# Loading x and its first weights block by block behind waits, with idle products on TensorE, in a two-layer trunk

**Profile.** How to read it: one execution, slowest core, us unless ns; L and a number is a source line. 1 busy time by engine, 2 the same in 40 slices (tenths; PEclk the granted TensorE clock), 3 DMA queues, 4 the chain that set the end, 5 groups by cost and what they waited for, 6 DMA issues and landing times.

```text
span 2164.0 us, 26694 instructions
## 1 busy us (share of the span) xinstructions
PE 2148.1 (99%) x11132; PEld 1822.9 (84%) x11132; DVE 1511.4 (70%) x1804; ACT 1007.4 (47%) x1151; POOL 15.9 (1%) x18
## 2 busy tenths in 40 slices
PE   7999999999999999999999999999999999999999
PEld 6888888888888888888887887888888888888887
DVE  4665566877777778777756646678777777777776
ACT  5765545444434434434456655454344444344342
POOL 0010000000000000000001000000000000000000
PEclk9999999999999999999999999999999999999999
DMA  6654455555555555555554544555555555555553
GB/s 207 202 165 155 136 181 183 185 189 198 182 188 194 184 187 194 175 194 195 191 172 156 175 149 144 179 185 185 187 184 201 184 195 185 186 194 189 182 194 136
DMA packets 293708, 391.90 MB, mean 181 GB/s; under 512 B 10944, under 2 KB 200180, under 8 KB 293588
## 3 DMA queue, kind: packets, MB, share of 16 engines
q1 hardware_dynamic: 293332, 390.00, 54.5%
q0 software_dynamic: 256, 0.20, 0.1%
HBM read 388.07 MB, written 2.10 MB: 180 GB/s over the span
## 4 chain that ended last, share of the span: by engine, by line
PE 99%; DMA 0%; ACT 0%; DVE 0%; SPq 0%; issue 0%; ACTq 0%
PE G L1365 15%; PE X L1365 15%; PE G L1306 13%; PE G L1308 12%; PE G L1307 12%; PE X L1366 8%; PE G L1366 8%; PE X L1306 4%; PE X L1307 4%; PE X L1308 4%; PE X L1637 1%; PE X L1567 0%; PE X L1347 0%; PE X L1627 0%; DMA xk<-in_x 0%; PE X L1572 0%
## 5 line engine op out<-in xcount | busy, mean ns | idle before, releaser
L829 DVE TENSOR_TENSOR lo<-raw,hi 128x2048 fp32r<-128x2048 f32 (+2 forms) x372 | 841.3, 2262 | 314.4 <-ACT hi L514 313.4
L514 ACT ACTIVATE hi<-raw 128x2048 fp32r<-128x2048 f32 (+2 forms) x372 | 704.1, 1893 | 620.4 <-PE G L1308 314.2
L1365 PE MATMUL G<-hx,hi 128*128 128x512 f32 x1408 | 497.4, 398 | 0.0
L1365 PE MATMUL X<-hx,hi 128*128 128x512 f32 x1408 | 496.7, 397 | 0.0
L1366 PE MATMUL X<-hx,lo 128*128 128x256 f32 x1408 | 395.2, 281 | 0.0
L1366 PE MATMUL G<-hx,lo 128*128 128x256 f32 x1408 | 395.2, 281 | 0.0
L1365 PEld LDWEIGHTS X<-hx,hi 128*128 128x128 f32 x1408 | 264.3, 188 | 64.5
L1365 PEld LDWEIGHTS G<-hx,hi 128*128 128x128 f32 x1408 | 264.4, 188 | 64.3
L1366 PEld LDWEIGHTS G<-hx,lo 128*128 128x128 f32 x1408 | 266.0, 189 | 0.8
L1366 PEld LDWEIGHTS X<-hx,lo 128*128 128x128 f32 x1408 | 266.0, 189 | 0.0
L1306 PE MATMUL G<-hi,hx 128*128 128x512 f32 (+1 forms) x512 | 201.0, 393 | 2.0 <-DVE lo L829 2.0
(11 more groups left out here) (250 smaller groups left out, 2196.5 us busy)
## 6 DMA issues: line engine op xcount, KB each, us to landing
raw<-in_w_up SPq DMA_DIRECT2D x176, 1024.0 KB, 5.1
raw<-in_w_down SPq DMA_DIRECT2D x88, 1024.0 KB, 5.0
raw<-in_w_in SPq DMA_DIRECT2D x56, 1024.0 KB, 5.2
raw<-in_w_out SPq DMA_DIRECT2D x32, 1024.0 KB, 4.9
raw<-in_w_uq SPq DMA_DIRECT2D x8, 768.0 KB, 4.6
raw<-in_w_in SPq DMA_DIRECT2D x8, 640.0 KB, 4.1
raw<-in_w_ukv SPq DMA_DIRECT2D x4, 1024.0 KB, 5.2
xk<-in_x SPq DMA_DIRECT2D x4, 512.0 KB, 11.0
```

The source lines that it names most:

```text
L514: act.activation(hi[:, k % SLOTS, 0:n], raw[:, k % SLOTS, 0:n], ACT.Copy).then_inc(hi_ready, 1)
L829: dve.tensor_tensor(lo[:, s, 0:n], raw[:, s, 0:n], hi[:, s, 0:n].bitcast(F32), ALU.subtract).then_inc(lo_ready, 1)
L1365: pe.matmul(bank, w_hi[:, at:at + P], hx[:, tile, :], start=tile == 0, stop=False)
```

**Timings so far.**

| what | before |
|---|---|
| device time, median of 3 runs | 2165.66 us (2165.43 to 2166.7) |
| profiled execution, its own time | 2165.79 us |
| span of that execution | 2164.0 us |
| TensorE busy (products) | 2148.1 us, 99% |
| VectorE / ScalarE / GpSimd busy | 70% / 47% / 1% |
| TensorE waiting for x (two waits) | 6.7 us, the longest 4.2 us |
| TensorE waiting for the first lo weights (one wait) | 2.0 us |
| constants: asked for, in use on VectorE | 0.74 us, 3.50 us |
| first block of x: asked for, first transpose | 1.65 us, 8.78 us |
| load rate from 10.8 to 17.2 us | 385 GB/s |
| bytes loaded by one load of weights / block of x | 1024 KB / 512 KB |

**Reference program.**

```python
for l in range(DEPTH):                      # DEPTH = 2
    h = rms_norm(x, attn_norm[l])           # x: 256 x 2048
    z = h @ w_in[l]                         # w_in[l]: 2048 x 3920
    z_cq, z_ckv, z_kr, z_q, z_k, z_v, z_a, z_g = split_cols(z, IN_SPLITS)
    a_out = mla_mixer(z_cq, z_ckv, z_kr, ...)
    g_out = gla_mixer(z_q, z_k, z_v, z_a, z_g, ...)
    x = x + jnp.concatenate([rms_norm(a_out, ...), g_out], axis=-1) @ w_out[l]
    h = rms_norm(x, ffn_norm[l])
    u = causal_dwconv(h @ w_up[l], conv_w[l], conv_b[l])
    x = x + (jax.nn.silu(u[..., :D_FF]) * u[..., D_FF:]) @ w_down[l]
```

**Patch.**

- SyncE asks for block 0 of x before the constants. The first chunk of weights is loaded in two halves, each with a semaphore of its own; they are split in halves, and the first two tiles of products wait for the first half alone.
- Blocks 1 to 3 of x are each asked for when the block in front has landed, each followed by its chunk of weights. The fourth chunk of weights thus stands ahead of the parameters. GpSimd's own loads wait for block 1 of x.
- ScalarE makes a tiny copy when the constants have landed, ahead of its first wait for x. It takes the four sums of squares of x (first layer) behind all the splits of the first chunk.
- TensorE makes 10 idle transposes before it turns block 0 of x and 16 after it. Block 1 is turned inside the first chunk's products, and blocks 2 and 3 one step later than before.

```diff
@@ -430,19 +433,26 @@
                 for q in range(4):
                     load(l, k + q, (4, 512), w_down[l, :, g * GROUP:g * GROUP + GROUP, 512 * q:512 * q + 512])
 
+            x_block(0)
             sp.dma_start(cst[:, :], t["consts"]).then_inc(const_landed, 16)
             sp.dma_start(rows[0:KT, FIRST_GAIN:FIRST_GAIN + P],
                          t["attn_norm"][0].rearrange("(a b) -> a b", b=P)).then_inc(gain_landed, 16)
-            x_block(0)
-            tokens(0, K_CQ, C_CQ, (0,))
-            x_block(1)
-            x_block(2)
-            tokens(0, K_CQ, C_CQ, (1,))
-            x_block(3)
-            tokens(0, K_CQ, C_CQ, (2,))
+            for n in range(2):
+                dst = raw[:, 0, 1024 * n:1024 * n + 1024].rearrange("p (a b) -> p a b", a=2)
+                src = w_in[0, :, 2 * n:2 * n + 2, C_CQ:C_CQ + 512]
+                if n == 0:
+                    sp.dma_start(dst, src).then_inc(head_landed, 16)
+                else:
+                    sp.dma_start(dst, src).then_inc(raw_landed[0], 16)
+            for q in range(1, 4):
+
+                sp.wait_ge(x_landed[q - 1], 16)
+                x_block(q)
+                tokens(0, K_CQ, C_CQ, (q,))
             parameters()
             for l in range(DEPTH):
-                tokens(l, K_CQ, C_CQ, (3,) if l == 0 else range(4))
+                if l > 0:
+                    tokens(l, K_CQ, C_CQ)
                 for q in range(4):
                     dst = slot(l, K_KV + q)[:, 0:4 * KV_WIDTH].rearrange("p (a b) -> p a b", a=4)
                     sp.dma_start(dst[:, :, 0:KV_LORA + ROPE],
@@ -477,6 +487,7 @@
 
         @block.gpsimd
         def _(pool):
+            pool.wait_ge(x_landed[1], 16)
             for l in range(DEPTH):
                 for i, name in enumerate(("q_norm", "k_norm")):
                     pool.dma_start(rope_gain[:, l, i, :], t[name][l:l + 1, NOPE:QK].to_broadcast([P, ROPE])).then_inc(rope_gain_landed, 16)
@@ -582,23 +593,30 @@
                         x_square(l + 1, 0, q - 1)
                         x_high(l + 1, 0, q - 1)
 
+            act.wait_ge(const_landed, 16)
+            act.activation(small[:, 174:175], eps, ACT.Copy)
             act.wait_ge(gain_copied, 1)
             x_high(0, 0, 0)
-            split(0, 0)
+            act.wait_ge(head_landed, 16)
+            act.activation(hi[:, 0, 0:1024], raw[:, 0, 0:1024], ACT.Copy).then_inc(head_high, 1)
+            act.wait_ge(raw_landed[0], 16)
+            act.activation(hi[:, 0, 1024:2048], raw[:, 0, 1024:2048], ACT.Copy).then_inc(hi_ready, 1)
             x_high(0, 0, 1)
             split(0, 1)
-            x_square(0, 0, 0)
             for l in range(DEPTH):
 
                 if l == 0:
+                    split(0, 2)
                     x_high(0, 0, 2)
-                    x_square(0, 0, 1)
-                x_high(l, 0, 3)
-                split(l, 2)
-                if l == 0:
-                    x_square(0, 0, 2)
-                x_square(l, 0, 3)
-                split(l, 3)
+                    split(0, 3)
+                    x_high(0, 0, 3)
+                    for q in range(4):
+                        x_square(0, 0, q)
+                else:
+                    x_high(l, 0, 3)
+                    split(l, 2)
+                    x_square(l, 0, 3)
+                    split(l, 3)
                 x_mean_root(l, 0)
                 split(l, 4)
                 split(l, 5)
@@ -972,16 +990,23 @@
             dve.tensor_copy(angles[:, 0, 0, :], X[:, 2, 0:ROPE // 2]).then_inc(angle_step, 1)
             dve.wait_ge(gain_copied, 1)
             x_low(0, 0, 0)
-            split(0, 0)
+            dve.wait_ge(head_high, 1)
+            dve.tensor_tensor(lo[:, 0, 0:1024], raw[:, 0, 0:1024], hi[:, 0, 0:1024].bitcast(F32), ALU.subtract).then_inc(head_low, 1)
+            dve.wait_ge(hi_ready, 1)
+            dve.tensor_tensor(lo[:, 0, 1024:2048], raw[:, 0, 1024:2048], hi[:, 0, 1024:2048].bitcast(F32), ALU.subtract).then_inc(lo_ready, 1)
             x_low(0, 0, 1)
             split(0, 1)
             for l in range(DEPTH):
 
                 if l == 0:
+                    split(0, 2)
                     x_low(0, 0, 2)
-                x_low(l, 0, 3)
-                split(l, 2)
-                split(l, 3)
+                    split(0, 3)
+                    x_low(0, 0, 3)
+                else:
+                    x_low(l, 0, 3)
+                    split(l, 2)
+                    split(l, 3)
                 x_sum(l, 0)
                 split(l, 4)
                 x_invert(l, 0)
@@ -1322,9 +1347,15 @@
 
             def first_chunk(l, q, between):
 
-                w_hi, w_lo = take(l, K_CQ + q)
+                if l == 0 and q == 0:
+                    pe.wait_ge(head_low, 1)
+                    w_hi, w_lo = hi[:, 0, :], lo[:, 0, :]
+                else:
+                    w_hi, w_lo = take(l, K_CQ + q)
                 for a in range(4):
                     tile = 4 * q + a
+                    if l == 0 and tile == 2:
+                        take(l, K_CQ)
                     pe.wait_ge(h_ready.sem, h_ready.at(l, max(4, tile + 1)))
                     for b in range(TT):
                         mm = tokens_pass(bank2(U_CQ)[:, b, :], hx[:, tile, :], b, w_hi[:, 512 * a:512 * a + 512],
@@ -1386,20 +1417,27 @@
                                 turn_x(l + 1, 0, q - 1)
                     mm.then_inc(slot_free, 1)
 
+            def warm(n):
+
+                for _ in range(n):
+                    pe.transpose(X[:, 0, 0:P], ident, ident)
+
             pe.wait_ge(const_landed, 16)
             pe.wait_ge(freq_spread, 1)
             pe.transpose(X[:, 2, 0:P], junk[:, 0:P], ident).then_inc(freq_turned, 1)
             pe.wait_ge(gain_landed, 16)
             pe.transpose(X[:, 3, 0:KT], rows[0:KT, FIRST_GAIN:FIRST_GAIN + P], ident[0:KT, 0:KT]).then_inc(gain_turned, 1)
+            warm(10)
             turn_x(0, 0, 0)
-            turn_x(0, 0, 1)
+            warm(16)
             for l in range(DEPTH):
 
                 if l == 0:
                     pe.wait_ge(angle_step, 1)
                     pe.wait_ge(gain_copied, 1)
-                first_chunk(l, 0, {1: 2, 3: 3} if l == 0 else {1: 3})
-                for q in range(1, 4):
+                first_chunk(l, 0, {1: 1, 3: 2} if l == 0 else {1: 3})
+                first_chunk(l, 1, {1: 3} if l == 0 else {})
+                for q in range(2, 4):
                     first_chunk(l, q, {})
                 if l == 0:
                     pe.wait_ge(rows_landed, ROW_LOADS * 16)
```

More of the change, by code:

```diff
@@ L235, in trunk_program @@
         gain_turned = semaphore("gain_turned")
+        head_landed = semaphore("head_landed")
+        head_high = semaphore("head_high")
+        head_low = semaphore("head_low")
         gain_copied = semaphore("gain_copied")
```

**Effect.** The edit hardly moved the run time (-0.13%).

| what | before | after |
|---|---|---|
| device time, median of 22 runs | 2165.97 us (2164.83 to 2166.96) | 2163.14 us (2162.83 to 2163.32) |
| span of the profiled execution | 2164.0 us | 2161.3 us |
| first product of the first chunk | 17.23 us | 14.01 us |
| transposes after the first chunk (chain) | 43.69 us | 40.96 us |

The ratio is 0.9987, with a 95% interval of 0.9981 to 0.9992: faster by 2.83 us, or 0.13%. The chain reaches the transposes behind the first chunk 2.73 us earlier than in the earlier trace rows, and the span is 2.7 us shorter. So all of the saving is made before that point, and none is lost behind it.

The account below looks back on a forecast made before the run. TensorE was taken as bound by the first block of x and its weights; the first chunk's end moving from 43.7 to 40.4 us saves 3.3 us, giving 2162.3 us, range 2159.3 to 2164.8.

Parts of the forecast that it names:

- within 0.2%: Whole kernel: the outcome that its time changes by no more than 0.2%, given a chance of 0.58.
- The constants land near 5 us and the ten idle transposes end near 8.5: Launch start: constants land behind x; ten transposes at 0.25 us each follow, so x is turned hardly earlier.
- the last three chunks of weights with one turn: From the second chunk's start near 23.0 us: three chunks of 5.45 and one turn of 1.0 end at 40.4.
- The first products start at 13.7 us, and at full pace: First chunk: without table load and with half a chunk, products start 3.5 us earlier, each passing in 0.23 us.
- The later turn of block 1 delays the second chunk to 23.0 us, with a wait of about 2 us: Second chunk: block 1 is turned after 12 products (2.75 us); its rounding and weights take some 6.6 us more.
- What the first chunk saves comes off the span one for one: After the first chunk: TensorE works nearly without a gap, so the 3.3 us saved there shortens the whole span.
- It could end slower if TensorE fell back to 0.43 us per product while it waits, some 6 us: Spaced loads bring last weights or parameters late: about 2168 us; chance of slower 0.06.
- the pace as a gain beside it: First chunk: 0.23 us per product after the idle transposes saves another 2.3 us on the 11 slow products.

**Why the prediction was right.**

The forecast was 2162.3 us, within 2159.3 to 2164.8, a saving of 3.3 us with "within 0.2%" the likeliest outcome. Measured were 2163.14 us, a saving of 2.83 us or 0.13%.

**The main cause.** The kernel gained 2.8 us because the first products start 3.2 us earlier: the load of ScalarE's table (1.28 us) was moved out of the stretch between turning and rounding x, and the first chunk of weights is split by halves (1.05 + 1.23 us ahead of the first product instead of 1.93 + 2.29). Each was undone alone. With the table load back in its place the kernel took 2164.78 us, and with the first chunk whole 2166.4 us; neither is then told apart from the kernel before (ratios 0.9997 [0.9988, 1.0006] and 1.0003 [0.9993, 1.0012]). Only a part of these two rises comes from the later start: the runs with a mean clock of 1.0 took 2164.54 and 2165.04 us in the median, so the start is worth 1.4 and 1.9 us, and the rest is a lower clock in four and six of the ten runs. Beside the earlier start, the faster pace of the first products (2.2 us) and what the late turn of block 1 gives back (0.9 and 1.7 us) nearly cancel.

The Trainium skill, *ScalarE: Activation LUTs*, section *What ACT_TABLE_LOAD costs*, gives about 1283 ns for the load; the trace agrees with 1.28 us. The same section adds a drain of about 1380 ns for every switch to a different set; at this first load the trace has the next operation at 11.49 us, right behind a load from 10.20 to 11.48, and shows no such time. Nor does a later load of the changed kernel, from 35.53 to 36.81 us: the operation ahead of it ends at 35.51, and the next begins at 36.83.

**What is in the change's name did not carry it.** With the three waits between the blocks of x taken out, the kernel took 2163.14 us, the same. With all idle products taken out it took 2163.3 us, 0.2 us more. The idle products do raise the pace from the first product on, 0.23 us each instead of 0.43 (2.2 us saved), but the ten that stand ahead of the turn of block 0 hold it back, though it has landed by 4.8 us. With those ten alone taken out the kernel took 2161.1 us.

What those ten use up is the earlier landing of block 0: before the change its load held TensorE until 8.78 us, and after it the block has landed by 4.8. Without the waits between the blocks it landed within 0.2 us of that, so the waits do not bring this. Whether it comes from asking for block 0 ahead of the constants, from holding back GpSimd's loads or from the rest of the new order was not tested alone; nor was the later place of the sums of squares on ScalarE.

**The steps, one by one.**

- *The constants land near 5 us and the ten idle transposes end near 8.5.* The constants were in use at 5.55 us and block 0 was turned from about 9.0: both some 0.5 us later than forecast. Of this 0.3 us reached the first products. The rest of what was off in the sum lies in the last three chunks of weights with one turn: forecast at 17.4 us, they took 17.7 (23.24 to 40.96). Most of that is the first product behind the wait, which holds the chain for 0.50 us and not 0.23.
- *The first products start at 13.7 us, and at full pace.* They started at 14.01, 0.23 us each: 0.3 us late, and the pace held.
- *The later turn of block 1 delays the second chunk to 23.0 us, with a wait of about 2 us.* It started at 23.24 after a wait of 1.7 us. With the turn put ahead of the first products the wait was gone and the kernel took 2160.3 us, so this give-back is shown, and 2.8 us large.
- *What the first chunk saves comes off the span one for one.* It ended 2.73 us earlier and the span is 2.7 us shorter.
- *It could end slower if TensorE fell back to 0.43 us per product while it waits, some 6 us.* This did not happen: TensorE waited for no load behind the constants, and all 22 runs have a mean granted clock of 1.0. The danger was real but smaller than priced. With the table load put back or the first chunk whole, TensorE stood without work for 2.6 and 3.6 us ahead of the first products; there some runs had a lower mean clock, and one step of 0.001 cost about 1.4 us.

What the forecast had not said is that the 2.2 us of pace are paid for: it counted the delay by the ten idle transposes in the start, and the pace as a gain beside it, without setting the one against the other. The sum is the same, but the reading is not: the idle products are nearly a zero in this kernel, and as they are placed they hide a further 2 us.

**What to carry to other kernels.**

Idle products placed ahead of an operation on the critical path delay it: the ten took 2.4 us and cost 2.0. Put them into a wait that is there anyway, behind the last thing that the path needs of TensorE. A table load or a long split in front of the first product can be taken off the path by an early small operation and by halving the first piece. Before loads are spaced, look whether anything waits for the landing: here the first block had landed 4 us before it was used. Leaving out the ten idle products and turning block 1 ahead of the products gained 2.0 and 2.8 us, each alone; whether the two add up was not run.

**What the runs showed of the hardware.**

- At the start of a launch the products pass at half pace while the granted clock reads 1.00: without idle products, 12 of them took 5.25 us in a stretch with 1.00, and later ones follow every 0.23 us. A fall within the launch is recorded: with the first chunk whole the reading was 0.50 (the lower of the clock's two levels, 1.2 GHz and not 2.4) from about 17.2 to 20.2 us, with products every 0.43 us. So at the start the length of a product tells the pace, and the reading does not.
- The pace rose while TensorE did nothing but transposes: 16 of them took 2.46 us, where ten before them took 2.39. The Trainium skill, *TensorE: Matmul & The Clock Gate*, section *Part 4: PE-mode transpose*, says, of one kernel that it measured, that the full clock does not engage for transposes in the transpose mode. For the float32 transposes of this kernel the measurement says otherwise; the profile lists them as MATMUL and does not show in which mode they ran.
- The clock did not fall in every run with a gap ahead of the first products. With a gap of 1.1 us none of 22 runs had a mean clock below 1.0, with 2.0 us (block 1 turned ahead of the products) none of 9, with 2.6 us four of 10, and with 3.6 us six of 10. One of the 9 still took 1.25 us more than their median, at a reading of 1.0, and this is not explained. A median over such runs mixes groups that lie 1.4 us apart.
